# Loading the experts' weight chunks two at a time in a mixture-of-experts decoder step

## The chip, the cores and the metric

The kernel runs on one core of one Trainium2 chip. The metric is the device time of one execution in microseconds; the number given for a kernel is the median of several runs.

## The reference: what is computed

One step of a hybrid decoder layer for 256 prompt tokens and 32 sample tokens (288 in all), model width 1024, everything in float32. An S5 state-space branch and a differential-attention branch run side by side and are merged; then comes a mixture of experts, and that is where the change lies:

```python
logits = (h @ w_router + b_router)                 # h: 288 x 1024, 32 experts
top_val, top_idx = lax.top_k(logits, 4)            # four experts for each token
gate = jax.nn.softmax(top_val, axis=-1)
...
gu = xb @ w_gu[e] + b_gu[e]                        # 1024 x 2048 of weights, 8 MB
g_lin = jnp.minimum(gu[:, 0::2], 7.0)
up = jnp.clip(gu[:, 1::2], -7.0, 7.0)
act = (up + 1.0) * (g_lin * jax.nn.sigmoid(1.702 * g_lin))
return act @ w_down[e] + b_down[e]                 # 1024 x 1024 of weights, 4 MB
```

The rows of the four experts of each token are then summed with their gates, the residual is added and a last norm is applied. Every expert has tokens here, so the weights of all 32 are read: 32 x 12 MB = 384 MB.

## The kernel before, in words

**The first part** (about 540 us of the profile) is the two branches, the router and the routing tables. Its weights go through a ring of twelve slots in SBUF, `ring`, each 128 partitions x 2048 floats (1 MB); the key pages of attention use slots 8 and 9 and the value pages slots 10, 11, 6 and 7 of the same ring.

**The experts** follow as 32 jobs. A job takes up to 64 rows of one expert. Its weights are twelve chunks of 1 MB: eight of `w_gate_up` (k = 0 to 7; a chunk is 128 rows of 2048 floats, so 8 KB for each partition) and four of `w_down` (a chunk is two blocks of 128 rows of 1024 floats, so two pieces of 4 KB for each partition). TensorE multiplies one gate/up chunk with four 64-column products of 512 columns in float32 (each issued as two passes, hence eight MATMUL records of one chunk), and a down chunk with as many. One job, number 14 (`SHARED`), has a second set of rows for the fullest expert, and does every chunk twice.

**The order of chunks** is fixed. Chunk number n counts over the whole kernel, 384 in all (`NMAIN`): first the eight gate/up chunks of job 0, and then, for each job j from 1, its eight gate/up chunks followed by the four down chunks of job j-1 (`gate_up_chunk`, `down_chunk`). On TensorE (line 1437 on) the products go in that same order. Between them stand: the bias products ahead of k = 0; after k = 1 four transposes of the activations of job j-1 (`turn`); after k = 3 one quarter of the selection of the next group's rows (`select`); and the down bias ahead of the first down chunk. All of these lie ahead of a chunk with an even number. For job 13 `select_shared` is put after k = 5.

**The slots.** Chunk n goes to slot `ROUND[n % 14]`: the twelve slots of the ring and two more in `more`, which is part of the arena (12 and 13). Two counters tie the queues together:

- SyncE issues each load (`load_chunk`, lines 527 to 553). Chunks 0 to 13 wait for whatever used the slot or the arena before (key and value pages, the products of the output projection, the routing masks). From chunk 14 on the wait is `c_free`, that is until TensorE has used chunk n-14.
- TensorE waits ahead of each chunk for the semaphore of its slot (`chunk`, line 1410) and adds one to `c_free` with the last product of the chunk.

SyncE's queue holds nothing else than these loads from line 527 on, with a register read of the expert's number for each job from job 4. All loads go over one queue to the core's 16 DMA engines; in the same stretch GpSimd writes the finished rows of each job to DRAM (`rows_out`, two transfers of 128 KB a job), and at the end reads them back for the sum. Of the extra jobs of lines 574 and 1466 none is run with these inputs.

Of the kernel before, what the change touches and what calls it, by code (L numbers as in the profile page):

```python
# [26 lines left out]
ds = bass.ds  # L27
# [5 lines left out]
NB = 8  # L33
# [6 lines left out]
NPG = PAST // PAGE  # L40
# [34 lines left out]
NSLOT = 12  # L75
# [69 lines left out]
_loads = [0] * NSLOT  # L145
# [6 lines left out]
NMAIN = 12 * NE  # L152
# [1 line left out]

ROUND = [9, 10, 11, 0, 1, 2, 3, 4, 5, 6, 7, 8, 12, 13]


def gate_up_chunk(j, k):  # L160
# [9 lines left out]
def chunk_slot(n):  # L170
    return ROUND[n % len(ROUND)]


def chunk_loaded(n):

    return (_loads + [0, 0])[chunk_slot(n)] + 16 * (n // len(ROUND) + 1)


def over_slot(c):

    return chunk_slot(NMAIN - 12 + c)
# [37 lines left out]
def build(nc, A):  # L219
    with ExitStack() as ctx:  # L220
# [7 lines left out]
        ring = sb("ring", [P, NSLOT, 2048])  # L228
# [127 lines left out]
        more = at(21472, 2, 2048)  # L356
# [71 lines left out]

        block = ctx.enter_context(nc.Block())

        def place_of(s):

            return ring[:, s, :] if s < NSLOT else more[:, s - NSLOT, :]

        def slot(name):
            return ring[:, SLOT[name], :]
# [30 lines left out]
        @block.sync  # L467
        def _(sp):
            def load(name, src, k):
                sp.dma_start(slot(name).rearrange("p (k n) -> p k n", k=k), src.rearrange("(k p) n -> p k n", p=P)  # L470
                             ).then_inc(loaded[SLOT[name]], 16)

            def load_block(name, w, c):
                for h in range(2):
                    load(f"{name}{c}{h}", w[h * 512:(h + 1) * 512, c * 512:(c + 1) * 512], 4)

            for t, (t0, n) in enumerate(TILES):
                sp.dma_start(x[0:n, t, :], xin[t]).then_inc(s_x, 16)
            sp.dma_start(pages[:, :], A["page_table"].rearrange("a b -> (a b)").unsqueeze(0)).then_inc(s_pages, 16)
            for c in range(4):  # L480
                load_block("w_in", A["w_in"][0], c)
            for i, name in enumerate(["ssm_b_re", "ssm_b_im"]):
                sp.dma_start(bin_[:, i], A[name][0].rearrange("(j a) p h -> (a p) j h", a=2)).then_inc(s_bc, 16)
            for i, name in enumerate(["ssm_c_re", "ssm_c_im"]):
                for a in range(2):
                    sp.dma_start(cdup[:, i, :, a * 64:(a + 1) * 64], A[name][0].rearrange("(c g) h p -> (g h) c p", c=NCT)
                                 ).then_inc(s_bc, 16)
            sp.wait_ge(s_pages, 16)

            w_gate, w_bs, w_ba, w_out = A["w_gate"][0], A["w_branch_ssm"][0], A["w_branch_attn"][0], A["w_out"][0]  # L490
            for idx in range(4 * NB):
                if idx >= 2:
                    sp.wait_ge(k_turned, 4 * (idx - 1))
                page_quarter(sp, ck, idx // 4, idx % 4, KSLOT + idx % 2, s_k[idx % 2])
                if idx == 1:
                    sp.wait_ge(act_full, ACT_JOB["u"] + 4)
                    load_block("w_gate", w_gate, 0)
                    sp.wait_ge(dve_full, DVE_JOB["smp"] + 1)
                    load_block("w_gate", w_gate, 1)
                if idx == 3:  # L500
                    sp.wait_ge(dve_full, DVE_JOB["k1"] + 1)
                    load_block("w_gate", w_gate, 2)
                if idx == 5:
                    sp.wait_ge(dve_full, DVE_JOB["v1"] + 1)
                    load_block("w_gate", w_gate, 3)
                if idx == GATE_AT + 6:
                    sp.wait_ge(act_full, ACT_JOB["gate"] + 4)
                    load("w_glu", A["ssm_w_glu"][0], 4)
                if idx == GATE_AT + 7:
                    load("w_bs0", w_bs[0:256, :], 2)  # L510
                if idx == GATE_AT + 10:
                    sp.wait_ge(act_full, ACT_JOB["gate"] + 8)
                    load("w_bs1", w_bs[256:512, :], 2)
                if idx == GATE_AT + 11:
                    load("w_ba0", w_ba[0:256, :], 2)
                if idx == GATE_AT + 14:
                    sp.wait_ge(act_full, ACT_JOB["gate"] + 12)
                    load("w_ba1", w_ba[256:512, :], 2)
                if idx == GATE_AT + 15:
                    load("w_out0", w_out[0:256, :], 2)  # L520
            sp.wait_ge(k_turned, NB * NPG)
            load("w_out3", w_out[768:1024, :], 2)
            sp.wait_ge(v_used, NB * 4)
            load("w_out1", w_out[256:512, :], 2)
            load("w_out2", w_out[512:768, :], 2)

            def load_chunk(n, e, k):

                s = chunk_slot(n)
                if n == 0:  # L530
                    sp.wait_ge(k_turned, NB * NPG)
                elif n == 1:
                    sp.wait_ge(v_used, NB * 4)
                elif n == 3:
                    sp.wait_ge(act_full, ACT_JOB["end"])
                    sp.wait_ge(dve_full, DVE_JOB["oT1"])
                elif n == 6:
                    sp.wait_ge(dve_full, DVE_JOB["bas"] + 1)
                elif n == 8:
                    sp.wait_ge(dve_full, DVE_JOB["out11"] + 1)  # L540
                elif n == 12:
                    sp.wait_ge(s_h2, 3)
                    sp.wait_ge(s_out, 64)
                elif n == 13:
                    sp.wait_ge(s_zero, 16)
                    sp.wait_ge(s_mask, 3)
                elif n >= len(ROUND):
                    sp.wait_ge(c_free, n - len(ROUND) + 1)
                if k < 8:
                    sp.dma_start(place_of(s), wgu[ds(e, 1), k, :, :].rearrange("o p n -> p (o n)")).then_inc(loaded[s], 16)  # L550
                else:
                    sp.dma_start(place_of(s).rearrange("p (k n) -> p k n", k=2),  # L552
                                 wdn[ds(e, 1), k - 8, :, :, :].rearrange("o p k n -> p (o k) n")).then_inc(loaded[s], 16)

            def expert_of(j):

                if j < FIXED:
                    return j
                if j == FIXED:
                    sp.wait_ge(s_route, 1)  # L560
                return sp.value_load(jobi[0:1, ORDER + j:ORDER + j + 1], min_val=0, max_val=NE - 1)

            for j in range(NE):
                e = expert_of(j)
                for k in range(8):
                    load_chunk(gate_up_chunk(j, k), e, k)
                if j:
                    for c in range(4):
                        load_chunk(down_chunk(j - 1, c), before, 8 + c)
                before = e  # L570
            for c in range(4):
                load_chunk(down_chunk(NE - 1, c), before, 8 + c)
            extra = extra_jobs(sp)
            with sp.Fori(0, NOVER) as o:
                with sp.If(extra > o):
                    e = sp.value_load(jobi[0:1, ds(o, 1)], min_val=0, max_val=NE - 1)
                    for c in range(12):
                        s = over_slot(c)
                        sp.wait_ge(c_free, o * 12 + (NMAIN - 12 + c + 1))
                        if c < 8:  # L580
                            sp.dma_start(place_of(s), wgu[ds(e, 1), c, :, :].rearrange("o p n -> p (o n)")).then_inc(loaded[s], 16)
                        else:
                            sp.dma_start(place_of(s).rearrange("p (k n) -> p k n", k=2),
                                         wdn[ds(e, 1), c - 8, :, :, :].rearrange("o p k n -> p (o k) n")).then_inc(loaded[s], 16)
                with sp.Else():
                    sp.wait_ge(s_route, 1)

# [326 lines left out]
        def _(pe):  # L914
# [494 lines left out]

            def chunk(n):  # L1410

                pe.wait_ge(loaded[chunk_slot(n)], chunk_loaded(n))
                return place_of(chunk_slot(n))

            def expert_down(j):
# [50 lines left out]
            with pe.Fori(0, NOVER) as o:  # L1466
                with pe.If(extra > o):
# [9 lines left out]
                    gate_up_bias(0)  # L1477
                    pe.wait_ge(e_overx, o + 1)
                    for c in range(8):
                        pe.wait_ge(loaded[over_slot(c)], o * 16 + (chunk_loaded(NMAIN - 12 + c) + 16))  # L1480
                        gate_up(place_of(over_slot(c)), xT[:, 0, c, 0:CAP], c == 7).then_inc(c_free, 1)
                    turn(j)
                    pe.wait_ge(e_aT, j + 1)
                    pe.wait_ge(e_y, j)
                    down_bias(0)
                    for c in range(4):
                        pe.wait_ge(loaded[over_slot(8 + c)], o * 16 + (chunk_loaded(NMAIN - 12 + 8 + c) + 16))
                        down(place_of(over_slot(8 + c)), c, aT).then_inc(c_free, 1)
                with pe.Else():
                    pe.wait_ge(s_route, 1)  # L1490
# [662 lines left out]
```

## Time and profile before

| | us |
|---|---|
| median of 3 runs | 1550.95 |
| lowest and highest of them | 1550.14, 1552.48 |
| the profiled execution's own time | 1548.4 |
| its span in the profile | 1546.8 |
| TensorE busy | 1405.2 (91% of the span) |
| VectorE, ScalarE, GpSimd busy | 399.1, 302.2, 120.9 |
| mean granted TensorE clock | 0.966 of full |
| moved by DMA | 524.22 MB, mean 339 GB/s |

The busy time of TensorE is that of the records with their modelled ends, so it does not say that the engine is the limit of a stretch. To find that, each stretch is read for two things: whether the DMA engines ever pause in it, and what TensorE's next product was released by. The experts' part runs from about 541 to 1503 us of the span, and the row gather, the weighted sum and the last norm follow.

### The profile page before, as it was taken

The page shows a single profiled execution, that of the slowest core. Times are in us where ns is not written, and L with a number is a line of the kernel's source. Part 1 is how long each engine was busy: PE and PEld are TensorE (multiplying, and loading weights), DVE is VectorE, ACT ScalarE, POOL GpSimd, SP SyncE. Part 2 cuts the span into 40 slices and gives each one's busy share as a digit, 9 for nine tenths or more (in the row PEclk, how much of TensorE's full clock was granted, in tenths as well). Part 3 has the DMA queues.
Part 4 walks back from the last instruction along what each step waited for, and adds up shares of the span by engine and source line. Part 5 has one row for each costly group of instructions (what it writes and reads, how often), then busy time and mean ns, then how long its engine had stood idle before and what let it go on. Part 6 is the DMA issues. An engine that isn't in the chain of part 4 may idle for free.

```text
span 1546.8 us, 19439 instructions
## 1 busy us (share of the span) xinstructions
PE 1405.2 (91%) x7035; PEld 613.2 (40%) x7035; DVE 399.1 (26%) x946; ACT 302.2 (20%) x540; POOL 120.9 (8%) x217
## 2 busy tenths in 40 slices
PE   5997999977899999999999999999999999988870
PEld 4455556545565533333333334333333333322210
DVE  1525776733442711111110100111011010011005
ACT  2125655656310100000000000100000000000001
POOL 1100122122210000000000000000000000000003
PEclk9999999989999999999999999999999999999995
DMA  8764576667498499999999999999999999999984
GB/s 293 258 210 142 202 266 208 195 231 250 151 347 202 177 339 418 420 421 420 418 419 420 422 417 420 419 389 414 420 420 420 417 420 422 420 417 419 420 323 153
DMA packets 128593, 524.22 MB, mean 339 GB/s; under 512 B 20465, under 2 KB 21202, under 8 KB 95730
## 3 DMA queue, kind: packets, MB, share of 16 engines
q1 hardware_dynamic: 107842, 464.42, 75.5%
q0 software_dynamic: 15984, 51.92, 10.3%
q10 hardware_dynamic: 4672, 6.64, 1.3%
q8 instruction: 57, 0.93, 0.2%
q14 instruction: 38, 0.31, 0.1%
HBM read 506.79 MB, written 16.14 MB: 338 GB/s over the span
## 4 chain that ended last, share of the span: by engine, by line
PE 70%; SPq 11%; DMA 8%; DVE 5%; ACT 3%; issue 2%; ACTq 1%; POOL 0%; POOLq 0%; DVEq 0%
PE psum L933 65%; SPq L552 7%; DMA ring<-in_w_down 6%; PE psum L936 5%; SPq L550 4%; DMA ring<-in_w_gate_up 1%; ACT arena L673 1%; DVE arena L2119 1%; DMA ring<-expert_rows,rowi 1%; ACTq L616 0%; DVE arena L1619 0%; DVE arena L1660 0%; DVE arena L1661 0%; DVE arena L1658 0%; DVE arena L2125 0%
## 5 line engine op out<-in xcount | busy, mean ns | idle before, releaser
L933 PE MATMUL psum<-ring,arena 128*64 128x512 f32 (+2 forms) x3216 | 748.5, 604 | 22.6 <-DMA ring<-in_w_gate_up 11.6
L933 PE MATMUL psum<-arena 128*32 128x128 f32 (+11 forms) x2430 | 425.6, 399 | 27.0 <-DVEq L1664 14.8
L933 PEld LDWEIGHTS psum<-ring,arena 128*64 128x64 f32 (+2 forms) x3216 | 224.8, 138 | 478.3 <-issue 403.4
L933 PEld LDWEIGHTS psum<-arena 128*32 128x32 f32 (+5 forms) x2430 | 193.0, 142 | 264.6 <-issue 214.2
L2064 DVE TENSOR_SCALAR arena<-psum 128x256 f32<-128x256 f32 x66 | 25.0, 420 | 656.7 <-PE psum L933 656.7
L933 PE MATMUL psum<-arena,ring 128*128 128x288 f32 (+2 forms) x544 | 137.2, 409 | 12.3 <-ACT arena L705 7.1
L933 PEld LDWEIGHTS psum<-arena,ring 128*128 128x128 f32 x544 | 102.5, 203 | 41.5 <-issue 7.8
L889 POOL DMA_DIRECT2D expert_rows<-arena x66 | 34.8, 532 | 1002.6 <-ACT arena L815 1002.6
L673 ACT ACTIVATE arena<-psum 128x512 f32<-128x512 f32 x128 | 69.8, 595 | 140.6 <-PE psum L936 140.3
L463 POOL DMA_DIRECT2D ring<-in_cache_v x128 | 68.9, 538 | 361.0 <-issue 348.9
L936 PE MATMUL psum<-cst,ring 128*128 128x128 f32 x512 | 72.3, 285 | 11.1 <-ACT arena L673 10.0
L805 ACT ACTIVATE arena<-arena 128x512 f32<-128x512 f32 x33 | 20.8, 631 | 264.3 <-DVE arena L2064 264.3
L936 PE MATMUL psum<-cst,arena 128*128 128x128 f32 (+2 forms) x291 | 48.7, 294 | 25.3 <-DMA cst<-in_consts 11.0
L936 PEld LDWEIGHTS psum<-cst,ring 128*128 128x128 f32 x512 | 55.2, 142 | 34.1 <-ACT arena L673 17.8
L815 ACT ACTIVATE arena<-psum 128x512 f32<-128x512 f32 x33 | 19.7, 597 | 244.2 <-PE psum L933 238.5
L936 PEld LDWEIGHTS psum<-cst,arena 128*128 128x128 f32 (+2 forms) x291 | 33.2, 148 | 65.5 <-issue 37.5
L800 ACT ACTIVATE arena<-psum 128x512 f32<-128x512 f32 x32 | 19.1, 597 | 201.8 <-PE psum L933 201.8
L809 ACT ACTIVATE arena<-psum 128x512 f32<-128x512 f32 x33 | 19.7, 597 | 182.4 <-PE psum L936 182.4
L2058 DVE TENSOR_SCALAR arena<-cst 64x128 f32<-64x128 f32 x32 | 8.9, 277 | 165.5 <-PE psum L933 165.4
L2075 DVE SCALAR_TENSOR_TENSOR arena<-arena 128x512 f32<-128x512 f32 x33 | 22.8, 692 | 10.1 <-PE psum L936 9.0
L2119 DVE SCALAR_TENSOR_TENSOR arena<-ring,arena 128x1024 f32<-128x1024 f32 (+1 forms) x12 | 15.4, 1282 | 38.2 <-DMA ring<-expert_rows,rowi 37.8
L2067 DVE TENSOR_SCALAR arena<-psum 128x256 f32<-128x256 f32 x66 | 24.6, 415 | 0.0
(262 smaller groups left out, 522.3 us busy)
## 6 DMA issues: line engine op xcount, KB each, us to landing
ring<-in_w_gate_up SPq DMA_DIRECT2D x220, 1024.0 KB, 19.4
ring<-in_w_down SPq DMA_DIRECT2D x110, 1024.0 KB, 22.1
arena<-in_w_gate_up SPq DMA_DIRECT2D x36, 1024.0 KB, 19.2
ring<-in_cache_v POOLq DMA_DIRECT2D x128, 256.0 KB, 4.4
ring<-in_cache_k SPq DMA_DIRECT2D x128, 256.0 KB, 4.0
arena<-in_w_down SPq DMA_DIRECT2D x18, 1024.0 KB, 23.1
expert_rows<-arena POOLq DMA_DIRECT2D x66, 128.0 KB, 5.7
ring<-in_w_in SPq DMA_DIRECT2D x8, 1024.0 KB, 17.0
```

The lines of the kernel that those rows point to most:

```text
L463: eng.dma_start(ring[:, place, j * 512:(j + 1) * 512], cache[ds(page, 1), :, :].rearrange("o p n -> p (o n)")).then_inc(done, 16)
L550: sp.dma_start(place_of(s), wgu[ds(e, 1), k, :, :].rearrange("o p n -> p (o n)")).then_inc(loaded[s], 16)
L552: sp.dma_start(place_of(s).rearrange("p (k n) -> p k n", k=2), wdn[ds(e, 1), k - 8, :, :, :].rearrange("o p k n -> p (o k) n")).then_inc(l ...
L673: nc.scalar.activation(KT[:, q % 2, j, :, :], psum[:, j % 2, :].rearrange("p (h c) -> p h c", h=H), ACT.Copy).then_inc(k_copied, 1)
L805: nc.scalar.activation(sig, gg, ACT.Sigmoid, scale=ALPHA).then_inc(e_sig, 1)
L889: pool.dma_start(ydram[ds(block * CAP, CAP), half * 512:half * 512 + 512], yS[half * CAP:half * CAP + CAP, :]).then_inc(e_out, 16)
L933: return nc.tensor.matmul(out, lhsT=a, rhs=b, start=start, stop=stop, skip_group_check=True)
L936: return nc.tensor.transpose(out, in_, ident[0:n, 0:n])
L2064: ins = TS(gg[:, b * 256:b * 256 + 256], psum[:, at_b + b, 0::2], LIMIT, None, ALU.min)
L2067: ins = TS(uu[:, b * 256:b * 256 + 256], psum[:, at_b + b, 1::2], LIMIT, -LIMIT, ALU.min, ALU.max)
L2075: STT(xa, uu, 1.0, gg, ALU.add, ALU.mult).then_inc(e_act, 1)
L2119: step(STT(x[0:n, t, :], ycomb[0:n, t, k, :], gk[0:n, t, k:k + 1], x[0:n, t, :], ALU.mult, ALU.add))
```

## The change

Chunks are loaded in pairs (n even, n+1): one transfer of 2 MB writes two neighbouring slots, on the semaphore of the first. TensorE waits ahead of either chunk of a pair for that one semaphore, so for both chunks. SyncE waits, from chunk 14 on, until both chunks that were in the two slots are used. To make the pairs neighbours, the round of slots begins with 10 instead of 9 and slot 9 comes after 8. The waits of the first seven pairs are moved together accordingly. The products, their order, the number of slots and the bytes are the same; there are 192 transfers in place of 384.

```diff
-ROUND = [9, 10, 11, 0, 1, 2, 3, 4, 5, 6, 7, 8, 12, 13]
+ROUND = [10, 11, 0, 1, 2, 3, 4, 5, 6, 7, 8, 9, 12, 13]
...
 def chunk_loaded(n):
-    return (_loads + [0, 0])[chunk_slot(n)] + 16 * (n // len(ROUND) + 1)
+    return (_loads + [0, 0])[chunk_slot(n - n % 2)] + 16 * (n // len(ROUND) + 1)
...
-        def place_of(s):
-            return ring[:, s, :] if s < NSLOT else more[:, s - NSLOT, :]
+        def place_of(s, n=1):
+            part = ring[:, s:s + n, :] if s < NSLOT else more[:, s - NSLOT:s - NSLOT + n, :]
+            return part if n > 1 else part[:, 0, :]
...
                 if n == 0:
-                    sp.wait_ge(k_turned, NB * NPG)
-                elif n == 1:
                     sp.wait_ge(v_used, NB * 4)
-                elif n == 3:
+                elif n == 2:
                     sp.wait_ge(act_full, ACT_JOB["end"])
                     sp.wait_ge(dve_full, DVE_JOB["oT1"])
+                elif n == 4:
+                    sp.wait_ge(dve_full, DVE_JOB["bas"] + 1)
                 elif n == 6:
-                    sp.wait_ge(dve_full, DVE_JOB["bas"] + 1)
-                elif n == 8:
                     sp.wait_ge(dve_full, DVE_JOB["out11"] + 1)
                 elif n == 12:
                     sp.wait_ge(s_h2, 3)
                     sp.wait_ge(s_out, 64)
-                elif n == 13:
                     sp.wait_ge(s_zero, 16)
                     sp.wait_ge(s_mask, 3)
                 elif n >= len(ROUND):
-                    sp.wait_ge(c_free, n - len(ROUND) + 1)
+                    sp.wait_ge(c_free, n - len(ROUND) + 2)
                 if k < 8:
-                    sp.dma_start(place_of(s), wgu[ds(e, 1), k, :, :].rearrange("o p n -> p (o n)")).then_inc(loaded[s], 16)
+                    sp.dma_start(place_of(s, 2), wgu[ds(e, 1), k:k + 2, :, :].rearrange("o k p n -> p (o k) n")
+                                 ).then_inc(loaded[s], 16)
                 else:
-                    sp.dma_start(place_of(s).rearrange("p (k n) -> p k n", k=2),
-                                 wdn[ds(e, 1), k - 8, :, :, :].rearrange("o p k n -> p (o k) n")).then_inc(loaded[s], 16)
+                    sp.dma_start(place_of(s, 2).rearrange("p c (k n) -> p c k n", k=2),
+                                 wdn[ds(e, 1), k - 8:k - 6, :, :, :].rearrange("o c p k n -> p (o c) k n")).then_inc(loaded[s], 16)
...
-                for k in range(8):
+                for k in range(0, 8, 2):
                     load_chunk(gate_up_chunk(j, k), e, k)
                 if j:
-                    for c in range(4):
+                    for c in range(0, 4, 2):
                         load_chunk(down_chunk(j - 1, c), before, 8 + c)
...
             def chunk(n):
-                pe.wait_ge(loaded[chunk_slot(n)], chunk_loaded(n))
+                pe.wait_ge(loaded[chunk_slot(n - n % 2)], chunk_loaded(n))
                 return place_of(chunk_slot(n))
```

The loops of the extra jobs are changed in the same way.

## Rows read from the trace of the kernel before

**Rows 1.** The page's rows in 40 equal slices (38.7 us each).

```profile
DMA  8764576667498499999999999999999999999984
GB/s 293 258 210 142 202 266 208 195 231 250 151 347 202 177 339 418 420 421 420 418 419 420 422 417 420 419 389 414 420 420 420 417 420 422 420 417 419 420 323 153
```

**Rows 2.** Busy time, TensorE clock, DMA share and GB/s in stretches of the experts' part.

```profile
588.00:793.00 205.00, 205.00 (x861) 71.73 (x858) 23.84 (x56) 17.55 (x29) 8.45 (x16) 1.00 1.02 420
...
914.00:1025.00 111.00, 110.84 (x476) 43.39 (x476) 11.68 (x26) 7.79 (x13) 2.11 (x4) 0.97 1.01 415
1025.00:1045.00 20.00, 20.00 (x88) 7.36 (x84) 1.28 (x4) 2.28 (x4) 2.11 (x4) 1.00 1.00 383
```

**Rows 3.** The chain that ended last, pieces in order of time: start, us, what.

```profile
568.28 27.54 PE psum L933 x114
596.41 27.54 PE psum L933 x114
...
819.74 22.79 DMA ring<-in_w_down
...
914.16 41.84 PE psum L933 x174
...
1482.99 18.48 DMA ring<-in_w_down
1501.52 1.96 PE psum L933 x8
```

**Rows 4.** Timeline of TensorE around 568 us.

```profile
568.21 3.65 PE L933 MATMUL psum<-ring,arena 128*64 128x512 f32 x16
...
583.24 1.94 PE L933 MATMUL psum<-ring,arena 128*64 128x512 f32 x8
```

**Rows 5.** Windows of 4 us around the start of the experts.

```profile
528.00:532.00 4.00, 4.00 (x16) 2.33 (x15) 3.65 (x17) 1.01 (x2) 0.00 (x0) 1.00 0.00 0
...
564.00:568.00 4.00, 4.00 (x15) 1.23 (x12) 0.00 (x0) 0.00 (x0) 0.00 (x0) 0.70 0.53 135
```

**Rows 6.** Gate/up loads issued at 577.1 and 578.9 us, and their time to landing.

```profile
L550 SPq DMA_DIRECT2D arena<-in_w_gate_up x1: 327/327/327, 577.1 to 577.1; - x1
DMA to landing us min/median/max: 4.9/4.9/4.9
...
L550 SPq DMA_DIRECT2D arena<-in_w_gate_up x1: 328/328/328, 578.9 to 578.9; - x1
DMA to landing us min/median/max: 6.4/6.4/6.4
```

**Rows 7.** Gate/up loads issued at 1040.6 and 1042.3 us, and their time to landing.

```profile
L550 SPq DMA_DIRECT2D ring<-in_w_gate_up x1: 333/333/333, 1040.6 to 1040.6; - x1
DMA to landing us min/median/max: 6.7/6.7/6.7
...
L550 SPq DMA_DIRECT2D ring<-in_w_gate_up x1: 332/332/332, 1042.3 to 1042.3; - x1
DMA to landing us min/median/max: 7.4/7.4/7.4
```

**Rows 8.** Timeline of TensorE at 914 us, ahead of the double job.

```profile
914.16 1.94 PE L933 MATMUL psum<-ring,arena 128*64 128x512 f32 x8 [0.52 <-DMA ring<-in_w_gate_up]
```

**Rows 9.** DMA from 588 to 793 us: packets, then issues with median us to landing.

```profile
DMA packets 15629, 86.04 MB, mean 420 GB/s; under 512 B 1514, under 2 KB 1514, under 8 KB 8754
...
ring<-in_w_gate_up SPq DMA_DIRECT2D x49, 1024.0 KB, 16.2
ring<-in_w_down SPq DMA_DIRECT2D x24, 1024.0 KB, 20.0
```

**Rows 10.** The same stretch in 40 slices of 5.1 us.

```profile
GB/s 412 423 424 420 427 412 417 427 425 419 425 404 414 432 427 422 424 408 404 428 430 425 419 408 412 425 427 422 424 409 410 424 420 430 425 406 409 424 427 416
```

**Rows 11.** Chunk 13, issued at 518.4 us: time to landing.

```profile
DMA to landing us min/median/max: 4.7/4.7/4.7
```

More of the change, by code:

```diff
@@ L564, in _ @@
                 e = expert_of(j)
-                for k in range(8):
+                for k in range(0, 8, 2):
                     load_chunk(gate_up_chunk(j, k), e, k)
                 if j:
-                    for c in range(4):
+                    for c in range(0, 4, 2):
                         load_chunk(down_chunk(j - 1, c), before, 8 + c)
                 before = e
-            for c in range(4):
+            for c in range(0, 4, 2):
                 load_chunk(down_chunk(NE - 1, c), before, 8 + c)
@@ L576, in _ @@
                     e = sp.value_load(jobi[0:1, ds(o, 1)], min_val=0, max_val=NE - 1)
-                    for c in range(12):
+                    for c in range(0, 12, 2):
                         s = over_slot(c)
-                        sp.wait_ge(c_free, o * 12 + (NMAIN - 12 + c + 1))
+                        sp.wait_ge(c_free, o * 12 + (NMAIN - 12 + c + 2))
                         if c < 8:
-                            sp.dma_start(place_of(s), wgu[ds(e, 1), c, :, :].rearrange("o p n -> p (o n)")).then_inc(loaded[s], 16)
-                        else:
-                            sp.dma_start(place_of(s).rearrange("p (k n) -> p k n", k=2),
-                                         wdn[ds(e, 1), c - 8, :, :, :].rearrange("o p k n -> p (o k) n")).then_inc(loaded[s], 16)
+                            sp.dma_start(place_of(s, 2), wgu[ds(e, 1), c:c + 2, :, :].rearrange("o k p n -> p (o k) n")
+                                         ).then_inc(loaded[s], 16)
+                        else:
+                            sp.dma_start(place_of(s, 2).rearrange("p c (k n) -> p c k n", k=2),
+                                         wdn[ds(e, 1), c - 8:c - 6, :, :, :].rearrange("o c p k n -> p (o c) k n")
+                                         ).then_inc(loaded[s], 16)
                 with sp.Else():
@@ L1479, in _ @@
                     for c in range(8):
-                        pe.wait_ge(loaded[over_slot(c)], o * 16 + (chunk_loaded(NMAIN - 12 + c) + 16))
+                        pe.wait_ge(loaded[over_slot(c - c % 2)], o * 16 + (chunk_loaded(NMAIN - 12 + c) + 16))
                         gate_up(place_of(over_slot(c)), xT[:, 0, c, 0:CAP], c == 7).then_inc(c_free, 1)
@@ L1486, in _ @@
                     for c in range(4):
-                        pe.wait_ge(loaded[over_slot(8 + c)], o * 16 + (chunk_loaded(NMAIN - 12 + 8 + c) + 16))
+                        pe.wait_ge(loaded[over_slot(8 + c - c % 2)], o * 16 + (chunk_loaded(NMAIN - 12 + 8 + c) + 16))
                         down(place_of(over_slot(8 + c)), c, aT).then_inc(c_free, 1)
```

## The prediction

> **What bounds the kernel now.** I read the slices first, then stretches cut where the chain changes its kind, then the chain, then single loads. From slice 15 (about 580 us) to slice 37 the slices say 413 to 422 GB/s, but for two of 389 and 414 around 1025 us [rows 1]; the stretches give a DMA share of 1.01 to 1.02 at 415 to 420 GB/s, and one dip of 383 between 1025 and 1045 us [rows 2]. So the experts' part is a stream of 384 MB that hardly pauses. At 420 GB/s a chunk (1.0486 MB) takes 2.50 us; with the rows written out (0.26 MB a job) a job takes (12.58 + 0.26) / 0.420 = 30.6 us. TensorE alone would need 28.1 us a job: that is the distance of two starts in the chain, 568.28 and 596.41 [rows 3]. TensorE is therefore faster by 2.5 us a job and lives on a reserve, the chunks that wait in the 14 slots. The chain shows the reserve come and go. From 568 us it names TensorE alone; by 819 us it names loads; from 914 us, when the double job 14 slows TensorE down, TensorE again; and in the end the loads, with the last chunk there at 1501.5 us and 1.96 us of products behind it [rows 3]. An end set by loads means: what counts is each moment in which the stream stands still, plus what TensorE has left to do when a load it stood waiting for has landed.
>
> The stream stands still only where all slots are full and the next load has to wait for TensorE. That happens in two places. **At the start** it is at 0 GB/s at 528 to 532 us, since 14 chunks are in and none is used, and still at 135 GB/s at 564 to 568 us, where load 22 waits for its slot [rows 5]. **At 1025 to 1045 us**, behind the double job, it runs at 383 [rows 2]: (420 - 383) / 420 x 20 = 1.8 us lost in that stretch.
>
> **The change, part by part.** A chunk's products take 1.71 us behind another chunk's: 3.65 us for the sixteen matmuls of two and 1.94 for the eight of one [rows 4]. This is the price of a pair at each place where one counter waits for two chunks in place of one.
>
> *Products, selection, transposes, clock:* the same instructions in the same order, and all that stands between chunks lies ahead of an even one, so nothing else queues behind the new waits of TensorE. Cost 0. On SyncE nothing but further loads queues behind a wait.
>
> *The first seven pairs:* chunk 12 now waits for the masks with chunk 13, which was issued at 518.4 us and landed 4.7 us later [rows 11]. The pair lands at 518.4 + 4.7 + 2.5 = 525.6 us. The other pairs wait at most for what chunk 8 waited for before. Chunk 12 is used only at 577.1, when load 26 goes out into its slot [rows 6]. Some 50 us cover it: cost 0. Without that cover it would cost those 2.5 us.
>
> *Place A, the full slots at the start.* Until the slots are no longer full, each load is tied to TensorE. The last load so tied is chunk 26, issued at 577.1 us, 4.9 us to landing, so 582.0; chunk 27 went out at 578.9 and landed 6.4 us later, at 585.3 [rows 6]. Now both go out at 578.9, when chunk 13 is used. Into an empty queue the pair lands 4.9 + 2.5 = 7.4 us later, at 586.3: +1.0. If what held up chunk 27 (it came 3.3 us behind 26, not 2.5) holds the pair up too, the whole 1.8 us between the two issues is lost. From there the stream is saturated, and all that follows by loads is later by this much: +1.0 to +1.8, I take +1.4. Weighed with a rule: the Trainium skill (DMA: Bandwidth & Descriptors, "Anatomy of one DMA") prices a transfer at about 2.0 us plus its bytes over 436 GB/s. By it a pair takes 6.8 us, place A costs +0.4, and the sum below would be 1.0 lower; the row's 4.9 us for one chunk, where the rule says 4.4, decides against it.
>
> *Place B, where TensorE takes over at 914 us.* The chunk that lands there is k = 3 of job 13, an odd one, and its eight matmuls are all that stands between the landing and the selection [rows 8]. Now its partner (k = 2) also waits for it, so two chunks stand behind the landing: +1.7. From here to the next stop of the stream TensorE sets the pace, and nothing takes this back.
>
> *Place C, the full slots near 1040 us.* Here the loads are tied to TensorE once more. The last tied pair: one issued at 1040.6, landing 6.7 later (1047.3), the other at 1042.3, landing at 1049.7 [rows 7]. Together they go out at 1042.3 and land 7.4 us later in an empty queue: 1049.7, +0. With the 6.7 us that the first really took, plus 2.5, 1051.5: +1.8. I take +0.8.
>
> *Place D, the end.* The last two down chunks land together at 1501.5 (plus the delays so far). Eight matmuls follow that landing now; then sixteen: +1.7. The rows' way out, the gather and the norm follow unchanged.
>
> *Fewer transfers.* Each transfer brings about 16 small packets (1514 under 512 B for 80 chunks and 16 row writes) [rows 9]; 192 transfers' worth of them go. No view prices them. Below, nothing: with a DMA share of 1.02 there is no gap between transfers to close [rows 2]. Above: if the fastest 5.1 us slice, 432 GB/s [rows 10], were the stream without any cost per transfer, then 432 / 420 is 2.9% and half of it would come back, 1.4% of 384 x 2.5 = 960 us, so 13 us. The share speaks for the near end: I take -1.
>
> Sum: 1.4 + 1.7 + 0.8 + 1.7 - 1.0 = +4.6 us. Against the profiled execution's own time, 1548.4, that is 1553.0; its span is 1546.8, the 1.6 us around it unchanged. The median of the runs is 1550.95, 2.5 above the profiled one, so I predict 1550.95 + 4.6 = 1555.5, +0.3%. A change under 0.2%, about 3.1 us, can't be told from none here.
>
> **The rivals.**
>
> *Less than can be told.* At A and C the queue is not empty when the pair goes out, and the pairs land when the second chunk landed before; only B and D are paid. 1.7 + 1.7 - 1.0 = +2.4, 1553.4. For it: chunk 27 already took 6.4 and the one at 1042.3 7.4 us, so they did queue. Against: at 564 to 568 us the stream was at a third of its rate, which is no queue at all. It decides once A and C together give under 0.7.
>
> *Faster.* Transfers of twice the size run at a higher rate. Priced at its bound: 5.6 - 13 = -7, 1543.5. The gain passes the costs from 5.6 / 960 = 0.6%, a stream at 422.5 instead of 420 GB/s. Against it: the share of 1.02, and slices that scatter from 404 to 432 whatever chunks they hold [rows 10]. The Trainium skill (same page, "Rules for kernel authors") asks for 1 MiB or more in a transfer and promises nothing beyond; the 420 GB/s at 1 MB agree.
>
> *A slower stream.* The gate/up transfers read one unbroken megabyte; now they go to and fro, 8 KB from one chunk and 8 KB from the next, a megabyte away. Down chunks already do so with 4 KB pieces, and their loads take 20.0 us to land where gate/up ones take 16.2 [rows 9]. Were 1% of the rate of the 256 gate/up chunks lost, 256 x 2.5 x 1% = 6.4 us come on top: 1550.95 + 4.6 + 6.4 = 1562. Against: the slices show no time in which a run of down chunks is slower, and time to landing is mostly queueing.
>
> **How the numbers follow.** Forecast 0.62, less than can be told 0.20, slower stream 0.10, faster 0.08. The forecast's own range, with all lower and all upper ends: 1.0 + 1.7 + 0 + 1.7 - 1 = 3.4 up to 1.8 + 1.7 + 1.8 + 1.7 = 7.0, so 1554.3 to 1558. To leave out no more than 2 in 10 the range goes down past the second case to 1551.5 and up to most of the slower stream, 1560.5. Slower by over 0.2%: nearly all of the forecast and the slower stream, 0.68; within 0.2%: the second case and the forecast's lowest edge, 0.24; faster 0.08.
>
> **What would show it.** In the profile after: 192 issues of 2048 KB; in the saturated stretches again 420 GB/s (more or less than 422 or 417 there would make me wrong about the stream). At the start the first issue from a used slot is at about 543.4 us in place of 541.7, and a pair issued at 578.9 that lands near 586.7. Single-landing waits of TensorE are gone; each wait for a load is followed by sixteen matmuls. The double job begins about 3 us later, the stream's dip behind it is deeper by some 2 us, and the chain ends with about 3.65 us of products behind the last landing, which comes about 2.9 us later, near 1504.4. If the last landing comes at 1501.5 or before, the delays at A to C were taken back by the stream.

## The result, and the profile after

The changed kernel is slower: 1559.85 us in the median against 1552.17 of the kernel before beside it, ratio 1.004 with a 95% interval of 1.0029 to 1.0052, so +6.2 us, between +4.5 and +8.1 (the two medians by themselves lie 7.7 us apart). Forecast were +4.6 us and 1555.5. Measured once more, in a second series, it was 1557.13 against 1551.82, ratio 1.0037 (1.0024 to 1.005), +5.7 us. One of the 15 executions of the changed kernel took 2190.44 us, at a mean granted clock of 0.621; the ratio leaves it out.

One warning on the noise: the kernel before, measured against itself, came out at 1.0014 (1.0003 to 1.0025). That interval leaves out 1, so the intervals do not cover all of the noise, and differences of 2 us between kernels are not told by the medians here. The profiles have to do it, and they are one execution each.

The page of the changed kernel, its slices in 40 parts and its loads (compare [rows 1]):

```profile
DMA  8654675567487589999999999999999999999974
GB/s 297 247 174 153 217 259 198 200 229 255 143 315 188 229 323 410 419 422 420 418 419 420 421 418 420 365 388 413 419 420 420 418 420 421 420 418 419 420 316 151
DMA packets 125516, 524.17 MB, mean 336 GB/s; under 512 B 17393, under 2 KB 18130, under 8 KB 92658
...
ring<-in_w_gate_up SPq DMA_DIRECT2D x110, 2048.0 KB, 23.4
```

The steady slices read 418 to 422 GB/s with loads of 2 MB as they did with 1 MB; packets under 512 B are fewer by 3072 (20465 on the page before), which is 16 for each of the 192 transfers saved. The dip behind the double job is deeper: 365 and 388 where there were 389 and 414. In stretches (columns as in [rows 2]):

```profile
588.00:793.00 205.00, 205.00 (x862) 71.79 (x862) 25.67 (x60) 18.01 (x30) 7.54 (x15) 1.00 1.02 419
793.00:914.00 121.00, 112.64 (x470) 38.30 (x468) 13.04 (x30) 9.09 (x15) 4.07 (x8) 1.00 1.02 420
914.00:1025.00 111.00, 110.39 (x462) 43.34 (x462) 11.95 (x27) 8.98 (x15) 3.17 (x6) 0.95 0.99 401
1025.00:1045.00 20.00, 20.00 (x92) 6.49 (x86) 1.28 (x4) 1.42 (x3) 1.05 (x2) 1.00 0.96 358
```

The chain that ended last (compare [rows 3]):

```profile
573.01 27.54 PE psum L935 x114
601.13 27.54 PE psum L935 x114
...
893.96 26.98 DMA ring<-in_w_gate_up
920.99 45.24 PE psum L935 x182
...
1489.35 23.64 DMA ring<-in_w_down
1513.03 3.68 PE psum L935 x16
```

It has the same shape: TensorE, loads, TensorE from the double job on, loads. Behind the last landing there are now sixteen matmuls in 3.68 us, where there were eight in 1.96.

**How the profiles are compared.** The experts do not begin at the same time in every run of one and the same kernel: the first product of job 0 stands at 539.7 us in one profile of the kernel before and at 544.4 in another. That shift arises before the change can act. So the profiles are compared by the distance from that first product to the end of the last one, and the stop behind the double job by the GB/s of the window from 914 to 1060 us: (420 - x) / 420 x 146 is the time lost in it. That window is fixed in each profile's own time, so it does not follow the shift; in the two profiles of the kernel before it gives 3.8 and 5.2 us. The rows of the changed kernel, first product and window:

```profile
544.46 7.09 PE L935 MATMUL psum<-ring,arena 128*64 128x512 f32 x32
```

```profile
914.00:1060.00 146.00, 145.39 (x612) 55.47 (x612) 16.03 (x37) 11.89 (x20) 5.28 (x10) 0.96 0.99 396
```

1513.03 + 3.68 - 544.46 = 972.25 us. For the kernel before, 1501.52 + 1.96 - 539.73 = 963.75. All kernels in this way:

| kernel | ratio to before (interval) | first product to end of last, us | GB/s 914 to 1060 | lost there, us | lost by half clock, us | clock, 556 to 568 |
|---|---|---|---|---|---|---|
| before | | 963.75 | 409 | 3.8 | 3.4 | 0.72 |
| before, again | 1.0014 (1.0003 to 1.0025) | 964.21 | 405 | 5.2 | 3.4 | 1.00 |
| changed | 1.004 (1.0029 to 1.0052) | 972.25 | 396 | 8.3 | 5.1 | 0.85 |
| changed, again | 1.0037 (1.0024 to 1.005) | 973.03 | 394 | 9.0 | 5.1 | 0.72 |
| TensorE waits for pairs | 1.0025 (1.0013 to 1.0037) | 969.48 | 396 | 8.3 | 5.1 | 1.00 |
| SyncE waits for pairs | 1.0025 (1.001 to 1.004) | 968.31 | 394 | 9.0 | 6.8 | 1.00 |
| changed, transfers of 1 MB | 1.0052 (1.0036 to 1.0068) | 971.41 | 398 | 7.6 | 3.4 | 0.86 |
| TensorE waits for fours | 1.0083 (1.0065 to 1.0102) | 976.64 | 391 | 10.1 | 3.4 | 0.73 |
| before, selection moved | 0.9988 (0.9977 to 1.0) | 962.32 | 419 | 0.3 | 5.1 | 0.83 |
| changed, selection moved | 1.0 (0.999 to 1.0009) | 966.11 | 413 | 2.4 | 5.1 | 0.73 |
| single chunks at the places | 1.0013 (1.0 to 1.0027) | 965.85 | 400 | 7.0 | 5.1 | 1.00 |
| last pair single | 1.0036 (1.0023 to 1.005) | 968.61 | 395 | 8.7 | 5.1 | 1.00 |
| moved, last chunk in halves | 0.9971 (0.9958 to 0.9985) | 962.39 | 419 | 0.3 | 5.1 | 0.77 |

The last two columns are of TensorE's granted clock: what it lost at the 48 matmuls of the selection, that is the sum of (1 - clock) x 4 us over the windows of 4 us around them, and the clock in the window from 556 to 568 us, in the stretch in which the loads are tied to TensorE at the start. Both sets of windows are in each profile's own time.

### The profile page after: what moved, and what is told of

It reads as the page before. It is cut to its first block, busy times and chain, and to the rows that moved or that the text cites. A ratio compares the mean times of both kernels' runs of the same rounds, so it can differ in the third digit from the quotient of the medians.

```text
span 1559.9 us, 18911 instructions
## 1 busy us (share of the span) xinstructions
PE 1406.8 (90%) x7035; PEld 620.0 (40%) x7035; DVE 399.2 (26%) x946; ACT 302.2 (19%) x540; POOL 122.0 (8%) x217
## 3 DMA queue, kind: packets, MB, share of 16 engines
q0 software_dynamic: 15984, 51.92, 10.1%
## 4 chain that ended last, share of the span: by engine, by line
PE 67%; DMA 14%; SPq 8%; DVE 5%; ACT 3%; issue 1%; ACTq 1%; POOL 0%; POOLq 0%; DVEq 0%
PE psum L935 63%; DMA ring<-in_w_down 10%; PE psum L938 5%; SPq L549 5%; SPq L552 4%; DMA ring<-in_w_gate_up 3%; ACT arena L675 1%; DVE arena L2121 1%; DMA ring<-expert_rows,rowi 0%; ACTq L618 0%; DVE arena L1621 0%; DVE arena L1663 0%; DVE arena L1662 0%; DVE arena L1660 0%; DVE arena L2127 0%
## 5 line engine op out<-in xcount | busy, mean ns | idle before, releaser
L935 PE MATMUL psum<-arena,ring 128*128 128x288 f32 (+2 forms) x544 | 140.8, 417 | 12.0 <-ACT arena L707 7.1
L2077 DVE SCALAR_TENSOR_TENSOR arena<-arena 128x512 f32<-128x512 f32 x33 | 22.8, 692 | 10.1 <-PE psum L938 9.0
```

The costliest lines, as they stand in the source:

```text
L935: return nc.tensor.matmul(out, lhsT=a, rhs=b, start=start, stop=stop, skip_group_check=True)
L2077: STT(xa, uu, 1.0, gg, ALU.add, ALU.mult).then_inc(e_act, 1)
```

## The experiments

**The changed kernel again.** No edit.

> The changed kernel once more, for a second profile. Theory (two chunks waited for at four places): against the kernel before +4.5 to +8 us; counted from the first product of job 0, the last landing comes 5.0 to 7.0 us later than before and 3.65 us of products follow it. Rival (half clock at the double job): the first changed profile had 10.2 us of half clock at about 936 us where the one before had 6.8; if that belongs to the change it is there again, if it is chance this profile may show 6.8 and a total smaller by 1.7.

Ratio 1.0037, +5.7 us; the distance is 9.3 us over the first profile of before. The last landing is 973.03 - 3.68 - (963.75 - 1.96) = 7.6 us later, above the 7.0 expected. The half-clock stretch had its longer form again, as the rival says that takes it for the change's.

**Only TensorE waits for pairs.**

```diff
-                pe.wait_ge(loaded[chunk_slot(n)], chunk_loaded(n))
+                for m in range(n, n - n % 2 + 2):
+                    pe.wait_ge(loaded[chunk_slot(m)], chunk_loaded(m))
```

> Loads as before, 1 MB each and each on its own slot's release; only TensorE waits for both chunks of a pair. Theory: it pays at the takeover at 914 us and at the end, +1.7 each, +3.4 us in all, and nothing at the two places of full slots. Rival that the cost lies in the transfers of 2 MB or in the later release: 0.

Ratio 1.0025, +3.9 us (2.0 to 5.7): the theory's 3.4, and not 0. The distance is 5.7 us longer, more than expected, and the profile shows why: this run had the long half-clock stretch at the double job, and one more in its last products, where the two chunks took 5.35 us instead of 3.65 at a granted clock of 0.61:

```profile
1496.70 5.35 PE L933 MATMUL psum<-ring,arena 128*64 128x512 f32 x16 [2.15 <-DMA ring<-in_w_down]
```

```profile
1496.00:1500.00 4.00, 3.30 (x9) 1.14 (x11) 0.00 (x0) 0.00 (x0) 0.00 (x0) 0.61 1.03 410
```

Each of the two is worth 1.7 us. Without them 2.3 us of the distance are left, or 1.9 against the second profile of before, which is under the 3.4 of the theory but not 0.

**Only SyncE waits for pairs.**

```diff
-                    sp.wait_ge(c_free, n - len(ROUND) + 1)
+                    sp.wait_ge(c_free, n - n % 2 - len(ROUND) + 2)
```

> Only SyncE waits for pairs: both loads of a pair, still 1 MB each, go out when both slots are free; TensorE waits for single chunks. Theory: it pays at the two places of full slots, together 1.4 to 3.3 us, and 1.96 us of products still follow the last landing. Rival that all of the loss is at TensorE or in the transfers' size: 0.

Ratio 1.0025, +3.9 us (1.6 to 6.2). The distance is 4.6 us longer, and the window to 1060 us lost 9.0 us where the kernel before lost 3.8 and 5.2. The end has its old form, one chunk:

```profile
1508.21 1.96 PE psum L933 x8
```

That does not yet show that the later release costs. This profile has the longest half-clock stretch of all at the selection:

```profile
924.00:928.00 4.00, 4.00 (x23) 3.48 (x22) 0.00 (x0) 0.00 (x0) 0.00 (x0) 0.82 1.03 411
928.00:932.00 4.00, 4.00 (x16) 3.41 (x16) 0.00 (x0) 0.00 (x0) 0.00 (x0) 0.50 1.02 410
932.00:936.00 4.00, 4.00 (x15) 2.83 (x16) 0.00 (x0) 0.60 (x1) 0.00 (x0) 0.50 1.03 422
936.00:940.00 4.00, 4.00 (x12) 0.99 (x10) 0.00 (x0) 0.00 (x0) 0.00 (x0) 0.50 1.01 424
```

That is 6.8 us lost, 3.4 more than in either profile of before. What is left for the release is 0.7 to 1.2 us of the distance, less than the 1.4 expected. The medians say that this kernel is slower; how much of it is the release and how much the clock is not shown.

**The changed kernel with transfers of 1 MB.**

```diff
-                    sp.dma_start(place_of(s, 2), wgu[ds(e, 1), k:k + 2, :, :]. ...).then_inc(loaded[s], 16)
+                    for i in range(2):
+                        sp.dma_start(place_of(chunk_slot(n + i)), wgu[ds(e, 1), k + i, :, :]. ...
+                                     ).then_inc(loaded[chunk_slot(n + i)], 16)
...
+                for m in range(n, n - n % 2 + 2):
+                    pe.wait_ge(loaded[chunk_slot(m)], chunk_loaded(m))
```

> The changed kernel with its round of slots, its release of pairs and TensorE's wait for both, but two transfers of 1 MB in place of one of 2 MB. Theory (the waits cost, the size does nothing): the time of the changed kernel within 1 us. Rival (2 MB transfers are slower or start later): faster than the changed kernel by 2 us or more. Rival (they save completions): slower than it by 1 to 2 us.

Ratio 1.0052, +8.1 us (5.6 to 10.6), beside +5.7 (3.7 to 7.8) of the changed kernel in the same series. The 3.8 us between their medians are outside the 1 us expected, but the intervals overlap, and the profiles order the two the other way: 971.41 against 972.25 and 973.03. The profile with 1 MB has the short half-clock stretch; with the long one it would stand 1.7 us higher, at 973.1, beside the changed kernel. So nothing here says that a transfer of 2 MB is the slower one over the whole: the waits alone bring the loss with 1 MB transfers. The second rival, that fewer transfers save 1 to 2 us, is not excluded: the ratios lie 2.3 us apart in its direction.

**The kernel before again.** No edit.

> The kernel before once more, for a second profile of it. Both theories: the same time within 0.2%. Rival (half clock): if the length of the half-clock stretch at the double job is chance, it may be 10.2 us here too, where the first profile had 6.8, and TensorE is then 1.7 us later behind it.

It came out at 1.0014 of itself, see above. Its profile kept the short half-clock stretch at the double job, so both profiles of the kernel before have the short form and both of the changed kernel the long one. It lacks another one. Two windows from 556 to 568 us, of the first profile of before and, below it, of this one:

```profile
556.00:568.00 12.00, 10.39 (x29) 2.95 (x26) 2.99 (x7) 0.63 (x1) 0.00 (x0) 0.72 0.85 315
```

```profile
556.00:568.00 12.00, 10.39 (x44) 3.30 (x42) 2.99 (x7) 1.45 (x2) 0.00 (x0) 1.00 0.98 375
```

One kernel, granted 0.72 of the clock in one run and all of it in the other, and since the loads hang on TensorE there, 315 GB/s against 375. By 914 us the loads stand 1.1 us apart: the landing behind which TensorE takes over comes 374.4 us after the first product in the first profile (914.16 - 539.73) and 373.3 in the second (917.75 - 544.43). Four more profiles have the full clock there (last column of the table).

**TensorE waits for four chunks.** As the first edit, with `n - n % 4 + 4`.

> Loads and slots as before, but TensorE waits ahead of each chunk for all of its group of four. Theory (products left behind a landing, paid at the takeover and at the end): four chunks and at the takeover the transposes too stand behind the landing, +5.9 there and +5.1 at the end, +11 us, and 7.1 us of products behind the last landing. Rival (waiting in groups costs a fixed amount or was chance): as with pairs, +3.4 to +4.

Ratio 1.0083, +12.9 us (10.1 to 15.8), and the distance is 12.9 us longer. Behind the last landing:

```profile
1509.45 1.12 PE L933 MATMUL psum<-arena 64*128 64x512 f32 x2 [0.69 <-ACT arena L809]
1511.16 7.09 PE L933 MATMUL psum<-ring,arena 128*64 128x512 f32 x32 [0.59 <-DMA ring<-in_w_down]
```

7.1 us, as computed: the products of the whole group. Doubling the group much more than doubled the cost, so it is no fixed price of waiting in groups.

**The selection moved.** `select_shared` (48 matmuls, ahead of the double job) and the copy that belongs to it go from job 13 to job 10.

```diff
-                    if k == 5 and j == SHARED - 1:
+                    if k == 5 and j == 10:
                         select_shared()
```

> The kernel before, with the selection of the second set of rows moved from job 13 to job 10, ahead of the time at which the loads set the pace. Theory: the slots no longer run full behind the double job, the stream keeps its 420 GB/s at 1025 to 1045 us and beyond, about -4.2 us (what the landings from chunk 183 to 211 take above their usual distance). Rival (the stop there is not what the end hangs on): 0.

The stop is gone. The two windows with the move and no pairs:

```profile
1025.00:1045.00 20.00, 20.00 (x85) 7.34 (x84) 1.23 (x5) 1.87 (x4) 2.11 (x4) 1.00 1.02 421
...
914.00:1060.00 146.00, 146.00 (x620) 50.90 (x618) 16.31 (x38) 12.49 (x21) 6.33 (x12) 1.00 1.02 419
```

The time, however, fell by 1.9 us (0 to 3.6), and the distance by 1.4 against one profile of before and 1.9 against the other, not by the 4.2 expected. The window loses 3.5 to 4.9 us less. Counted by the landings of the single loads, the stream is 2.8 us ahead of the first profile of before from chunk 207 to chunk 341, and 1.4 us at the end, so half of the gain is lost again in the last forty chunks; why is not settled.

**The changed kernel with the same move.**

> The changed kernel with the same move. Theory: without full slots behind the double job nothing ties the loads to TensorE again, so both the takeover and the second stop are free of charge: only the start (about 2) and the end (1.7) are paid, +3.7 to +4 against the kernel with the move alone, and 6 to 7.5 us less than the changed kernel without the move. Rival (the takeover's delay stays whatever follows): +5.5 to +7 against the kernel with the move alone.

The distance is 966.11 - 962.32 = 3.8 us longer than with the move alone, as the theory has it. The ratios, 1.0 (0.999 to 1.0009) and 0.9988 (0.9977 to 1.0), differ by 0.12%, 1.9 us; taken at their ends they allow -1.6 to +5, so the rival's 5.5 to 7 is outside, as it is by the distance. The takeover is free when no full slots follow. Against the changed kernel without the move it is 0.37% or 5.7 us less, a little under the 6 to 7.5 expected. The stop is not all gone in pairs, though: the window reads 413 GB/s, 2.4 us lost.

**Single chunks at the places only.** The changed kernel, with a test `single(n)`: such chunks are released, loaded and waited for one by one, on their own slot's semaphore.

```diff
+def single(n):
+    return 14 <= n < 42 or 152 <= n < 216 or n >= NMAIN - 2
...
-                    sp.wait_ge(c_free, n - len(ROUND) + 2)
+                    sp.wait_ge(c_free, n - len(ROUND) + (1 if single(n) else 2))
```

> The changed kernel, but chunks 14 to 41, 152 to 215 and the last two are loaded, released and waited for one by one; the other 290, the first 14 among them, stay in pairs of 2 MB. Theory (a pair costs only where the slots are full, where TensorE takes over and at the end): the time of the kernel before, 0 within 1.5 us, with 1.96 us of products behind the last landing. Rival (2 MB transfers or pair waits cost something in the steady stretches, or the changed first seven waits do): a good part of the +6 stays, about three quarters by the count of chunks.

Ratio 1.0013 (1.0 to 1.0027), +2.0 us, just over the 1.5 allowed and the same as the kernel before against itself. The distance is 1.6 to 2.1 us over the two profiles of before; the long half-clock stretch, which this profile had, is worth 1.7 us. With 290 of 384 chunks still in pairs of 2 MB, three quarters of +6 would be +4.5; the interval ends at +4.2, close below. Interval and distance together say that the steady stretches pay nothing that can be told. What did not come as expected is the end: 34 matmuls in a row stand in the chain there,

```profile
1500.64 8.16 PE psum L959 x34
```

because the pair ahead (chunks 378 and 379) held TensorE up, and the last landing was no longer what it waited for.

**Only the last pair single.** `single(n)` is `n >= NMAIN - 2`.

> The changed kernel with its last pair alone loaded and waited for as two chunks. Theory: 1.7 us less than the changed kernel, so +4 to +5 against the kernel before, and one chunk, 1.96 to 2.0 us of products, behind the last landing in place of 3.7. Rival (the end is not where it is lost): no difference from the changed kernel.

Ratio 1.0036, +5.6 us: not told from the changed kernel by the medians. The distance is 968.61, 3.6 and 4.4 us under its two profiles, more than one pair can explain. Part of it is older than the edit: with the full clock from 556 to 568 us, the landing of the takeover came 374.3 us after the first product (918.35 - 544.01), where the changed kernel has 376.5 and 376.9 (920.99 - 544.46 and 916.44 - 539.59). The expectation for the end missed: the chain has again 8.16 us with 34 matmuls behind the pair 378, 379. Setting one pair free gives back only part of the 1.7 us, as the pair ahead of it then ends later than the last landing allows.

**A version to beat both.** The kernel before with the move, and its last chunk in two transfers of 0.5 MB:

```diff
+                if n == NMAIN - 1:
+                    for i in range(2):
+                        sp.dma_start(place_of(s)[:, i * D:i * D + D], wdn[ds(e, 1), k - 8, :, i, :]. ...
+                                     ).then_inc(s_lasthalf if i else loaded[s], 16)
```

> Meant to be the fastest: the kernel before with the selection moved to job 10 (measured ratio 0.9988), and its very last chunk loaded as two halves of 0.5 MB, the second waited for only ahead of the last four matmul records. Theory: grain is what is paid at the end, so half a chunk less, -0.86 us, stands behind the last landing (1.1 us instead of 2.0); together -2 to -4 us against the kernel before. Rival (a smaller last transfer lands later by its own fixed part): no gain beyond that of the move.

1546.53 against 1551.25, ratio 0.9971 (0.9958 to 0.9985), -4.5 us: the fastest of all by its median, and faster than the kernel before by more than the 2 us by which that differed from itself. That the halves have a share in it is not shown. Its distance, 962.39, is that of the move alone (962.32), and the chain has the last two chunks as one block behind the landing of the one before:

```profile
1482.00 19.08 DMA ring<-in_w_down
1501.13 3.68 PE psum L937 x16
```

## Why the prediction was right, point by point

**What bounds it.** Right. The stream reads 419 to 420 GB/s in the steady stretches, before and after, with 1 MB and with 2 MB.

**Products and the first seven pairs, 0.** Nothing contradicts it: the changed kernel's first product stands at 544.46 and 539.59 us in its two profiles, the kernel before's at 539.73 and 544.43.

**Place A, +1.0 to +1.8, taken +1.4.** The mechanism holds, the size was too small. The rows of the changed kernel that answer to [rows 6] are the pair issued at 583.6 us (26 and 27), below the pair ahead of it:

```profile
L549 SPq DMA_DIRECT2D ring<-in_w_gate_up x1: 368/368/368, 576.6 to 576.6; - x1
...
DMA to landing us min/median/max: 9.3/9.3/9.3
...
L549 SPq DMA_DIRECT2D arena<-in_w_gate_up x1: 368/368/368, 583.6 to 583.6; - x1
...
DMA to landing us min/median/max: 8.7/8.7/8.7
```

583.6 + 8.7 = 592.3, less the shift of 4.7 us between the two profiles' first products, is 587.6: 2.3 later than the 585.3 of before. The second profile of the changed kernel has the pair at 578.7 with 9.0 us to landing, 2.5 later than before. What the prediction had wrong is the empty queue: the pair ahead landed at 576.6 + 9.3 = 585.9, 2.3 us behind the issue of this one. The first pair into a used slot, issued at 548.2 us with nothing else of the weights under way, took 7.7 us, close to the 7.4 that I put together; the 6.8 of the Trainium skill (DMA: Bandwidth & Descriptors, "Anatomy of one DMA"), an estimate by its formula, which the page gives for transfers issued by GpSimd and not for SyncE's, was further off.

With pairs at both ends and transfers of 1 MB, chunk 27 landed 6.7 us behind its issue at 584.3, which is, less the shift of 5.0, 0.7 us later than before. At the takeover the loads of that kernel are 1.7 us later than in the first profile of before, against 2.1 and 2.4 in the changed kernel. So by the takeover the waits alone make most of place A; whether the size of the transfers adds a half microsecond there is not settled.

**Place B, +1.7.** Right. The row that answers to [rows 8], and those after it:

```profile
920.99 3.65 PE L935 MATMUL psum<-ring,arena 128*64 128x512 f32 x16 [0.61 <-DMA ring<-in_w_gate_up]
924.57 3.44 PE L935 MATMUL psum<-arena 128*128 128x256 f32 x12
927.94 3.65 PE L935 MATMUL psum<-ring,arena 128*64 128x512 f32 x16
931.53 9.62 PE L935 MATMUL psum<-arena 128*128 128x64 f32 x48
941.08 6.44 PE L935 MATMUL psum<-ring,arena 128*64 128x512 f32 x16
```

3.65 us behind the landing where 1.94 stood. But "nothing takes this back" needs the condition that the move brought out: it is paid because the full slots behind it tie the loads to TensorE again.

**A term that was put at nothing.** Under "products, selection, transposes, clock" the prediction says cost 0. The last of these rows takes 6.44 us for sixteen matmuls. The windows of the changed kernel show half clock from about 937 us (PEclk, third column from the right):

```profile
936.00:940.00 4.00, 4.00 (x17) 3.46 (x17) 0.00 (x0) 0.00 (x0) 0.00 (x0) 0.56 1.03 420
940.00:944.00 4.00, 4.00 (x13) 1.84 (x14) 0.00 (x0) 0.60 (x1) 0.00 (x0) 0.50 1.02 425
944.00:948.00 4.00, 4.00 (x12) 1.00 (x8) 0.43 (x2) 0.00 (x0) 0.00 (x0) 0.66 1.01 428
```

(0.44 + 0.50 + 0.34) x 4 = 5.1 us lost. In the first profile of before there were two such windows:

```profile
928.00:932.00 4.00, 4.00 (x18) 3.42 (x17) 0.00 (x0) 0.00 (x0) 0.00 (x0) 0.52 1.02 410
932.00:936.00 4.00, 4.00 (x14) 1.42 (x15) 0.00 (x0) 0.60 (x1) 0.00 (x0) 0.62 1.03 426
```

(0.48 + 0.38) x 4 = 3.4 us. Whether the 1.7 between them are the change's is open. Against it: the kernel with both waits in pairs and 1 MB transfers had the short form, and the kernel before with the selection moved, without any pair, lost 5.1 us at the 48 matmuls in their new place. For it: at the old place both profiles of before have the short form and both of the changed kernel the long one.

**Place C, 0 to +1.8, taken +0.8.** This one is only what is left over. The window lost 8.3 - 3.8 = 4.5 us more; less 1.7 for the takeover and 1.7 for the clock, 1.1 are left. With the other pairings of the two profiles on each side it is -0.3 to 1.8, and by the run with 1 MB transfers, which had the clock of before, 7.6 - 3.8 - 1.7 = 2.1 or, against the second profile of before, 0.7. These figures do not contradict the range, and they do not show the size.

**Place D, +1.7.** Right: 3.68 against 1.96 us.

**Fewer transfers, -1.0.** Nothing of it is seen in the rates. It would be 0.4 of 420 GB/s, less than a window resolves. The run that puts the 192 transfers back is 2.3 us slower by the ratios and equal by the profiles, so it neither shows the credit nor excludes it. The prediction had no row that priced it, and 0 would have been the choice to take. "Rules for kernel authors" of the same page of the Trainium skill asks for 1 MiB or more in a transfer and promises nothing beyond that; the 420 GB/s at either size agree.

In sum: 2.3 + 1.7 + 1.1 + 1.7 = 6.8 us at the four places, and 1.7 of clock, make 8.5, which is 972.25 - 963.75; as place C was got as a remainder, this is a ledger and no check. Over all four pairings of profiles the difference is 8.0 to 9.3 us. The forecast had 4.6: place A short by 0.9, the credit of 1.0, 0.3 at place C, and the clock. Of its own signs two missed for the same reasons: the last landing comes 6.8 us later, counted from the first product, and not 2.9, and the double job starts 5.5 us later (947.45 - 544.46 against 937.21 - 539.73) and not about 3.

So the forecast was right in its mechanism and its direction, and its number was helped by luck. The measured +6.2 and +5.7 are 1.8 to 3.6 us under what the profiles say, and why is not settled. The 1559.85 us lie above the 1558 at which the forecast's own range ends, and inside the stated one only because that was drawn up to 1560.5 for the slower stream, which did not come true; 1.2 us of it is that the kernel before was itself slower beside it, 1552.17 instead of 1550.95.

**The rivals.** "Less than can be told" (+2.4) is out: its premise, that at A and C the pairs land when the second chunk did, failed at A. "Faster" and "a slower stream" are out by the steady 419 to 420 GB/s, and the second also by the 1 MB transfers, which cost as much.

## What to carry to other kernels

In this kernel, where the stream of loads sets the end and already runs without a gap, a coarser grain bought nothing that can be told. Its price can be worked out ahead: list the places at which one side stops for the other (slots full, takeover, end), and at each charge what one more unit of the grain takes on the waiting side. A delay of the compute engine where it takes over cost nothing here once the loads were no longer tied to it later, so look for the next full ring. And before a few microseconds are put down to a change, see whether the same kernel profiled twice shows them too.

## What was not expected of the hardware

- The granted clock is not the same from run to run at the same place in one kernel: from 556 to 568 us it was 0.72 in one profile of the kernel before and 1.00 in another, with 315 and 375 GB/s of loads beside it. In both kernels a half-clock stretch came in the run of 48 matmuls on 64 columns ahead of the double job (0.50 of 2.4 GHz, so 1.2 GHz). It cost 3.4 us in four of the 13 profiles, 5.1 in eight and 6.8 in one, and it moved with the 48 matmuls when they were moved.
- A transfer of 2 MB took 7.7 us to land when none of the weights was under way (548.2 us), and 8.7 with the pair ahead still landing (583.6 us). One of 1 MB took 5.3 us with none under way (541.7 us), and 4.9 and 6.4 for two issued 1.8 us apart (577.1 and 578.9 us).
